# The S5 layer reads the first MLP's rows from SBUF, its input weights are requested inside that MLP, and the MLP's own first weights and input rows are moved in buffers and in order

## The diff under test

S5 reads its row tiles from `facc`, where the first MLP leaves them; the loads into three buffers are gone, and SyncE's other S5 loads come in another order (the tiles that overlap `facc` in SBUF wait until the rows there are normed). S5's input weights are requested by GpSimd once the last table of the preparation is written, ahead of the MLP's last residual additions; the first gain row is requested by SyncE likewise. In GLA the last three normed rows (positions 14, 15 and 16) get buffers of their own in `qin` and `kin`, so their squares do not wait for an earlier store. The residual addition of row 16 goes from GpSimd to VectorE. The first up block is requested in two halves, at steps 12 and 13; the second up block and the first two down blocks are requested behind the barrier, once parts of the MLP's rows have arrived.

```diff
--- before.py
+++ after.py
...
@@ -307,6 +306,8 @@
         m.S0bf = [sb(f"S0bf{i}", [128, H, DV], BF16) for i in range(2)]
         m.xin = m.xt + m.xr + [x[:, :, :].rearrange("p h v -> p (h v)") for x in m.S0]
         m.identf = m.E[:, 0, 0:128]
+        spare = [x[:, 2 * i:2 * i + 2, :].rearrange("p h t -> p (h t)") for x, i in ((m.qin[0], 0), (m.qin[0], 1), (m.kin[0], 0))]
+        m.hm = [m.hn[k % 2] if k < HM[14] else spare[k - HM[14]] for k in range(17)]
         m.xrow = [m.xr[p % 2] if p < 15 else m.xt[p % 2] for p in range(17)]
         m.oTs = sb("oTs", [128, 8, 64], F32)
         m.T = sb("T", [128, H, DV], F32)
@@ -428,7 +429,7 @@
     def store_hm(p):
         k = HM[p]
         sp.wait_ge(s.hn, hm_done(p))
-        sp.dma_start(out=rows_of(p, "xh_"), in_=m.hm[k % 2][0:rows_at(p), :]).then_inc(s.hm_out[k % 2], 16)
+        sp.dma_start(out=rows_of(p, "xh_"), in_=m.hm[k][0:rows_at(p), :]).then_inc(s.hm_out[k % 2], 16)
 
     load_x(0)
     sp.dma_start(out=m.ident[:], in_=T["ident_bf"]).then_inc(s.const_in, 16)
@@ -781,10 +782,10 @@
             act.wait_ge(s.x_in[p % 2], x_again(p))
         else:
             act.wait_ge(s.xo, p + 1)
-        if k >= 2:
+        if 2 <= k < HM[14]:
             act.wait_ge(s.hm_out[k % 2], 16 * (k // 2))
         src = m.xt[p % 2] if p < HM_FIRST else m.xrow[p]
-        act.activation(out=m.hm[k % 2][0:n, :], in_=src[0:n, :], func=AF.Square, scale=1.0 / 32, accum_out=m.stat3[0:n, k % 4:k % 4 + 1]).then_inc(s.presq, 1)
+        act.activation(out=m.hm[k][0:n, :], in_=src[0:n, :], func=AF.Square, scale=1.0 / 32, accum_out=m.stat3[0:n, k % 4:k % 4 + 1]).then_inc(s.presq, 1)
 
     for p in range(6):
         prenorm(p)
...
@@ -1054,6 +1055,9 @@
     for h in range(H):
         dve.tensor_scalar(out=m.T[:, h, :], in0=m.T[:, h, :], scalar1=m.lfin[:, h, 0:1], scalar2=None, op0=ALU.mult).then_inc(s.Tfin, 1)
     postnorm(16)
+    dve.wait_ge(s.ring_dve, RING.emptied(("op", 16)))
+    dve.wait_ge(s.x_in[0], x_again(4) + 16)
+    dve.tensor_tensor(out=m.xrow[16][:, :], in0=m.ntmp[:, :], in1=m.xrow[16][:, :], op=ALU.add).then_inc(s.xo, 1)
     hm_scale(15)
     hm_scale(16)
     bar.close(dve, 1)
@@ -1161,10 +1165,9 @@
             turned(t + 1)
         if t + 11 <= TILES:
             rstd_pre(t + 11)
-        if t == 12:
+        if t in (12, 13):
             pool.wait_ge(s.ring_full, RING.full(("q", 3, 3)))
-            load_wu(0)
-            load_wu(1)
+            load_wu(0, t - 12)
         for p in hm_slot(t):
             hm_rstd(p)
     rstd_post(13)
@@ -1174,14 +1177,10 @@
     rstd_o(16)
     residual(14)
     hm_rstd(13)
-    pool.wait_ge(s.ring_full, RING.full(("v", 15, 1)))
-    load_wd(0)
-    load_wd(1)
     rstd_post(15)
     residual(15)
     hm_rstd(14)
     rstd_post(16)
-    residual(16)
     hm_rstd(15)
     hm_rstd(16)
     bar.close(pool, 1)
@@ -1543,7 +1542,7 @@
 
     return 16 * sum(len(BLK_ROWS[i]) for i in range(bi % 3, bi + 1, 3))
 
-def mlp_sp(sp, T, m, s, bar, L, src, dst, hsrc=None):
+def mlp_sp(sp, T, m, s, bar, L, src, dst, hsrc=None, late=None):
     def load_x(k):
         j = x_slot(L, k)
         sp.dma_start(out=m.xt[j][0:ROWS[k % 17][1], :], in_=src(k % 17)).then_inc(s.xt_in[j], 16)
@@ -1561,6 +1560,8 @@
         load_x(k)
     if L == 0:
         prep_sp_jobs(sp, T, m.q, s.q)
+        prep_close_sp(sp, s.q)
+        late()
     for i in range(17):
         sp.wait_ge(s.xo, 17 * L + i + 1)
         sp.dma_start(out=dst(i), in_=m.facc[0:ROWS[i][1], i, :]).then_inc(s.y_out[i % XT], 16)
@@ -1568,8 +1569,6 @@
             load_x(17 + i + XT)
     for i in range(XT):
         sp.wait_ge(s.y_out[i], 16 * len(range(i, 17, XT)) * (L + 1))
-    if L == 0:
-        prep_close_sp(sp, s.q)
 
 def x_slot(L, k):
 
@@ -1722,8 +1721,8 @@
     norm(16)
 
 def mlp_weights(pool, T, m, s, L):
-    def load_wu(b):
-        for k0 in (0, 4):
+    def load_wu(b, part=None):
+        for k0 in (0, 4) if part is None else (4 * part,):
             pool.dma_start(out=m.wu[b % 2][:, k0:k0 + 4, :], in_=w_chunks(T["w_up"][L][:, b * 512:(b + 1) * 512], k0, 4)).then_inc(s.wu_in[b % 2], 16)
 
     def load_wd(b):
@@ -1731,10 +1730,15 @@
 
     return load_wu, load_wd
 
-def mlp_pool(pool, T, m, s, L):
+def mlp_pool(pool, T, m, s, L, late=None):
     load_wu, load_wd = mlp_weights(pool, T, m, s, L)
     if L == 0:
+        pool.wait_ge(s.hin_in[2], hin_count(2))
+        load_wd(0)
         prep_pool_setup(pool, m.keep, m.q, s.q, 0)
+        pool.wait_ge(s.hin_in[1], hin_count(4))
+        load_wu(1)
+        load_wd(1)
         prep_pool_setup(pool, m.keep, m.q, s.q, 1)
     for b in range(NSB):
         pool.wait_ge(s.psu, UPS * L + 20 * (b + 1))
@@ -1747,6 +1751,10 @@
         if L == 0:
             for job in prep_share(2 * b + 1):
                 prep_job(pool, m.q, s.q, job)
+    if L == 0:
+        pool.wait_ge(s.q.job_out, 32 * 2 * PARTS)
+        pool.wait_ge(s.q.tab_out, 16 * PARTS)
+        late()
     for i in range(17):
         n = ROWS[i][1]
         pool.wait_ge(s.normed, 17 * L + i + 1)
@@ -1790,8 +1798,8 @@
         m.Ug = m.Us[0:16, :].rearrange("p (g r c) -> p g r c", g=NG, r=4)
         m.zs = m.Us[32:48, :].rearrange("p (t d) -> p t d", t=4)
         m.win = sb("win", [128, 8, D], BF16)
-        m.xt = [sb(f"xs{i}", [128, D], F32, AT["ac2"] + 4096 * i) for i in range(3)]
-        m.hn = [sb(f"hs{i}", [128, D], BF16, AT["ac2"] + 12288 + 2048 * i) for i in range(2)]
+        m.x = mm.facc
+        m.hn = [sb(f"hs{i}", [128, D], BF16, AT[n]) for i, n in enumerate(("gA1", "gB1"))]
         m.wa, m.wb = m.win, sb("wb", [128, 8, D], BF16, AT["ac2"])
         m.gain = sb("gain", [128, D], F32)
         m.eps = mm.eps
...
@@ -1841,11 +1848,13 @@
     s.xr_in, s.xr_out = [sem(f"sxr_in{i}") for i in range(3)], [sem(f"sxr_out{i}") for i in range(3)]
     return s
 
-def s5_sp(sp, T, m, s, bar, src):
-    def load_x(p):
-        i = a_tile_of(p)
-        sp.dma_start(out=m.xt[p % 3][0:ROWS[i][1], :], in_=src(i)).then_inc(s.x_in[p % 3], 16)
-
+def s5_sp_gain(sp, T, m, s):
+    def late():
+        sp.dma_start(out=m.gain[:], in_=bc_rows(T["g_pre_mix"][1:2, :])).then_inc(s.gpre_in, 16)
+
+    return late
+
+def s5_sp(sp, T, m, s, bar):
     def load_W2(j):
         sp.dma_start(out=m.W2[j % 3][:, :, :, :].rearrange("p a b n -> p a (b n)"), in_=T["w2_dr"][j]).then_inc(s.W2_in[j % 3], 16)
 
@@ -1869,31 +1878,22 @@
         for r in range(8):
             sp.dma_start(out=m.D[j % 2][16 * r:16 * r + 16, :, :], in_=rows.rearrange("g c x -> c g x")[:, :, 16 * r:16 * r + 256]).then_inc(s.D_in[j % 2], 16)
 
-    sp.dma_start(out=m.gain[:], in_=bc_rows(T["g_pre_mix"][1:2, :])).then_inc(s.gpre_in, 16)
-    for p in range(17):
-        if p >= 3:
-            sp.wait_ge(s.hn, p - 2)
-        load_x(p)
-        if p == 2:
-            sp.dma_start(out=m.h0[:, :, :, :], in_=T["s5h0"]).then_inc(s.par_in, 16)
-            sp.dma_start(out=m.dI[:, :, :], in_=T["s5dI"]).then_inc(s.par_in, 16)
-        if p == 4:
-            load_W2(0)
-            load_X(0)
-        if p == 8:
-            load_X(1)
-            load_W2(1)
-        if p == 9:
-            sp.wait_ge(s.us_out, 16)
-            for t in range(4):
-                sp.dma_start(out=m.Us0[:, 3 - t, :], in_=T["us_dr"].rearrange("(b t) d -> t b d", t=4)[t]).then_inc(s.us_in, 16)
-        if p == 10:
-            load_tab(0)
-        if p == 12:
-            load_tab(1)
-            load_W2(2)
-        if p == 14:
-            turn_K(0)
+    sp.dma_start(out=m.h0[:, :, :, :], in_=T["s5h0"]).then_inc(s.par_in, 16)
+    sp.dma_start(out=m.dI[:, :, :], in_=T["s5dI"]).then_inc(s.par_in, 16)
+    load_W2(0)
+    load_W2(1)
+    load_tab(0)
+    sp.wait_ge(s.hn, 2)
+    load_X(0)
+    sp.wait_ge(s.hn, 3)
+    load_X(1)
+    sp.wait_ge(s.hn, 8)
+    sp.wait_ge(s.us_out, 16)
+    for t in range(4):
+        sp.dma_start(out=m.Us0[:, 3 - t, :], in_=T["us_dr"].rearrange("(b t) d -> t b d", t=4)[t]).then_inc(s.us_in, 16)
+    load_tab(1)
+    load_W2(2)
+    turn_K(0)
     sp.wait_ge(s.hn, 17)
     sp.dma_start(out=m.gain[:], in_=bc_rows(T["g_post_mix"][1:2, :])).then_inc(s.gains_in, 16)
     for j in range(-1, PARTS - 1):
@@ -2154,10 +2154,9 @@
     def rstd(p):
         i = a_tile_of(p)
         n = ROWS[i][1]
-        act.wait_ge(s.x_in[p % 3], 16 * (p // 3 + 1))
         if p >= 2:
             act.wait_ge(s.psT, p - 1)
-        act.activation(out=m.hn[p % 2][0:n, :], in_=m.xt[p % 3][0:n, :], func=AF.Square, accum_out=m.stat[0:n, p % 4, 0:1]).then_inc(s.sumsq, 1)
+        act.activation(out=m.hn[p % 2][0:n, :], in_=m.x[0:n, i, :], func=AF.Square, accum_out=m.stat[0:n, p % 4, 0:1]).then_inc(s.sumsq, 1)
         act.wait_ge(s.sumsq, p + 1)
         act.activation(out=m.stat[0:n, p % 4, 1:2], in_=m.stat[0:n, p % 4, 0:1], func=AF.Sqrt, scale=1.0 / D, bias=m.eps[0:n, 0:1]).then_inc(s.std, 1)
 
@@ -2266,7 +2265,7 @@
         dve.wait_ge(s.std, p + 1)
```

(21 more changed lines are left out.)

## The program it belongs to

```python
def _trunk(x, gla_h0, s5_h0_re, s5_h0_im, prm):
    for i in range(DEPTH):                      # DEPTH = 2
        j = i // N_MIXERS
        h = _rmsnorm(x, prm['g_pre_mix'][i])
        if i % N_MIXERS == 0:
            m, st = _gla_mixer(h, gla_h0[j], ...)
        else:
            m, sr, si = _s5_mixer(h, s5_h0_re[j], s5_h0_im[j], ...)   # begins with u = h @ w_in
        x = x + _rmsnorm(m, prm['g_post_mix'][i])
        h = _rmsnorm(x, prm['g_pre_mlp'][i])
        f = jnp.square(jax.nn.relu(h @ prm['w_up'][i])) @ prm['w_down'][i]
        x = x + _rmsnorm(f, prm['g_post_mlp'][i])
```

## The kernel as it stood

| | |
|---|---|
| time before, median of 3 runs | 1878.1 us (1875.15 to 1879.26) |
| profiled execution: its own time, and the span of its slowest core | 1874.59 us, 1873.0 us |
| spans of the eight cores in it | 1851.9 to 1873.0 us |
| mean granted TensorE clock of the cores in it | 0.932 to 0.941 of full speed |
| TensorE matmuls busy | 1622.9 us (87%) |
| VectorE, ScalarE, GpSimd busy | 867.6 us (46%), 784.6 us (42%), 761.7 us (41%) |
| stages by the chain of waits | GLA to about 484 us, first MLP to about 1002 us, S5 and then the second MLP to the end |
| share of the chain by engine | TensorE 70%, VectorE 9%, ScalarE 5%, DMA 5%, "issue" 5%, GpSimd 3% |

### Its profile

The page is one execution under the profiler, slowest core; times in us unless marked ns, Lnnn a source line. Parts: engine busy times, 40 slices in busy tenths (PEclk is TensorE's granted clock), DMA queues, the critical chain, the costliest instruction groups (busy, mean ns, idle before and its releaser), DMA issues.

```text
span 1873.0 us, 28870 instructions; the slowest of 8 cores (1851.9 to 1873.0 us)
## 1 busy us (share of the span) xinstructions
PE 1622.9 (87%) x9472; PEld 813.7 (43%) x9472; DVE 867.6 (46%) x1133; ACT 784.6 (42%) x1543; POOL 761.7 (41%) x722
## 2 busy tenths in 40 slices
PE   2878787986499999999991897989899999999996
PEld 1434333433244444444450354534444455444443
DVE  4455546644201766653343338945550323443235
ACT  4245445544255322443541344524346343223453
POOL 2064445775347768766433003445540000000034
PEclk8789888998799999999996897989999999999998
DMA  9932223574703342433357548553731221222145
GB/s 188 196 94 101 91 90 107 174 185 112 223 1 58 73 96 62 103 75 74 102 169 199 170 99 195 144 127 118 167 132 26 43 46 24 45 34 35 23 158 180
DMA packets 105791, 203.30 MB, mean 109 GB/s; under 512 B 10144, under 2 KB 54320, under 8 KB 105648
## 3 DMA queue, kind: packets, MB, share of 16 engines
q1 hardware_dynamic: 70704, 148.84, 25.5%
q0 software_dynamic: 33712, 48.29, 17.2%
q10 hardware_dynamic: 1232, 4.33, 0.6%
HBM read 187.84 MB, written 61.87 MB: 133 GB/s over the span
## 4 chain that ended last, share of the span: by engine, by line
PE 70%; DVE 9%; issue 5%; ACT 5%; DMA 5%; POOL 3%; SPq 1%; POOLq 0%; ACTq 0%; DVEq 0%
PE psd_m L1628 25%; PE psu_m L1608 22%; PE ring_g L552 5%; PE big_s L2109 4%; PE ring_g L541 3%; PE ring_g L628 3%; PE big_s L1976 2%; DMA win_s<-s_w_in 2%; DMA xh_p<-hn_g 1%; DVE hn_m L2372 1%; DVE mt_s L2365 1%; DMA S_g<-xp 1%; DVE hs_s L2269 1%; PE big_s L2060 1%; PE big_s L2058 1%
## 5 line engine op out<-in xcount | busy, mean ns | idle before, releaser
L1717 DVE TENSOR_TENSOR facc_m<-psd_m,facc_m 128x1024 f32<-128x1024 f32 (+1 forms) x204 | 249.8, 1224 | 525.4 <-PE psd_m L1628 525.3
L1608 PE MATMUL psu_m<-hT_m,wu_m 128*128 128x424 bf16 (+4 forms) x2560 | 467.1, 344 | 14.0 <-ACT ar_m L1660 13.7
L1628 PE MATMUL psd_m<-wd_m,aT_m 128*128 128x512 bf16 (+1 forms) x2176 | 476.6, 380 | 2.8 <-ACT facc_m L1674 2.6
L1660 ACT ACTIVATE ar_m<-psu_m 128x424 bf16<-128x424 f32 (+4 forms) x320 | 166.2, 522 | 452.9 <-PE psu_m L1608 450.6
L1608 PEld LDWEIGHTS psu_m<-hT_m,wu_m 128*128 128x128 bf16 x2560 | 249.0, 99 | 229.3 <-issue 25.1
L1628 PEld LDWEIGHTS psd_m<-wd_m,aT_m 128*128 128x128 bf16 (+1 forms) x2176 | 212.1, 99 | 262.5 <-issue 43.5
L1651 ACT ACTIVATE aT_m<-ar_m 128x424 bf16<-128x424 bf16 (+4 forms) x320 | 168.1, 546 | 1.7 <-ACT qtab_m L1427 1.7
L1755 POOL TENSOR_TENSOR facc_m<-facc_m,xt_m 128x1024 f32<-128x1024 f32 (+1 forms) x34 | 79.9, 2351 | 149.8 <-DVE facc_m L1707 149.8
L1378 POOL TENSOR_TENSOR qar_m<-qar_m 128x512 bf16<-128x512 f32 x64 | 83.3, 1302 | 55.6 <-DMA xb_dr<-qar_m 28.2
L1727 POOL DMA_DIRECT2D wu_m<-w_up x32 | 24.7, 776 | 173.6 <-PE psu_m L1608 170.3
L628 PE MATMUL ring_g<-wout_g,oT_g 128*128 128x512 bf16 (+1 forms) x272 | 70.9, 420 | 20.1 <-DVE qin_g L904 5.2
(11 more groups left out here) (349 smaller groups left out, 2305.8 us busy)
## 6 DMA issues: line engine op xcount, KB each, us to landing
wu_m<-w_up POOLq DMA_DIRECT2D x32, 512.0 KB, 8.0
wd_m<-w_down POOLq DMA_DIRECT2D x16, 1024.0 KB, 11.4
xr_g<-xp SPq DMA_DIRECT2D x17, 512.0 KB, 4.8
S_g<-sg SPq DMA_DIRECT2D x16, 512.0 KB, 4.0
glas<-S_g SPq DMA_DIRECT2D x16, 512.0 KB, 4.0
xt_m<-xa_p SPq DMA_DIRECT2D x16, 512.0 KB, 5.3
xb_p<-facc_m SPq DMA_DIRECT2D x16, 512.0 KB, 3.4
xs_s<-xb_p SPq DMA_DIRECT2D x16, 512.0 KB, 4.6
```

The source lines that it names most:

```text
L1608: ins = pe.matmul(m.psu[k % 2][:, 0:n], lhsT=m.wu[w % 2][:, kc, f % 4 * 128:(f % 4 + 1) * 128], rhs=m.hT[:, kc, t0:t0 + n], start=(kc == 0 ...
L1628: ins = pe.matmul(m.psd[kd % 2][0:n, half * 512:(half + 1) * 512], lhsT=a_rows(m, b, bi, f, i), rhs=m.wd[(b + f // 4) % 2][:, f % 4, half ...
L1660: act.activation(out=m.ar[k % 2][:, 0:n], in_=m.psu[k % 2][:, 0:n], func=AF.Relu).then_inc(s.relu, 1)
L1717: dve.tensor_tensor(out=m.facc[0:n, i, :], in0=m.psd[kd % 2][0:n, :], in1=m.facc[0:n, i, :], op=ALU.add).then_inc(s.f, 1)
```

## A guess before measuring

TensorE is busy 87% of the span, so time can only be won where it idles. 25 us at S5's entry plus 15 us at GLA's end make 40 us off 1878.1 us: 1838 us, between 1828 and 1850 us.

## Measured

Faster: a run takes 2.3% less time than it did.

The changed kernel takes 1836.3 us (median of 6 runs); the kernel before, timed beside it, takes 1876.93 us. The ratio is 0.9772, with a 95% interval of 0.9751 to 0.9794: between 39 and 47 us less, and 43 us by the ratio itself (0.0228 x 1877). The prediction was 1838 us, in a range of 1828 to 1850 us. (The ratios in this document leave out executions in the chip's slower state; medians printed beside them are of all runs.)

What follows compares the result with a forecast made beforehand.

Steps and rivals of the forecast that it cites:

- First term: Between first MLP and S5: with weights and rows on chip at the barrier, S5's first product starts 25 us earlier.
- The step that S5's input products keep their pace: Front of S5, paced by norming and transposing row tiles: should keep its pace, so no gain counted.
- Second term: GLA's end: own buffers remove the 8.78 us buffer wait at 468 us; last store near 472 instead of 484 us, 12 us.
- Third term: GLA: halving requests at step 12 shortens the 10.86 us buffer wait at 407 us; 4 us counted, as TensorE has other work.
- 1 us given back: Entry of the first MLP: the first down block now comes beside the MLP's first inputs, costing 1 us.
- The rival: MLP's first blocks or S5's middle: late weights or reordered table loads hold TensorE over 40 us; about 1885 us, slower with 0.02.

## Review

### Why the prediction was right

**The main cause of the 43 us is that S5's input weights no longer start their transfer behind the barrier.** Before, they were requested at 1002.4 us and took 29.37 us, with TensorE idle. With this one part put back into the changed kernel, the gap from the MLP's last product to S5's first grew from 18.8 to 37.0 us and the kernel took 1853.7 us instead of 1836.3 us (0.9902 of the kernel before, instead of 0.9772).

**First term: 25 us at the entry of S5, counted as the weights' transfer less about 6 us for the first tile's norm and transposes.** Measured are 23.1 us (41.9 to 18.8 us, median of the cores; 44.0 to 18.8 us on core 5, which the forecast was worked out for). The two parts can be told apart, as each was put back alone. With the rows on chip but the weights requested behind the barrier the gap is 37.0 us, 4.9 us less than before; with the weights early but the rows loaded from DRAM it is 22.6 us, 19.3 us less; with both it is 18.8 us. The rows help even while the weights are late, which the forecast did not count: without the row loads beside them the weights landed in 22.4 us instead of 27.2 us (medians of the cores). The 6 us left are as forecast: on core 5 the last store ends at 979.3 us and the first product starts about 6 us later. The rest of the 18.8 us is the tail of the MLP: last norm, residual addition, store, barrier.

**The step that S5's input products keep their pace was slightly wrong: they got 3.4 us shorter** (77.8 to 74.4 us). What changed is a collision between VectorE and GpSimd, and what TensorE's clock does behind it. The timeline of core 5 before, and behind it two stretches of time with what each engine was busy in them; the third figure from the end is TensorE's granted clock (1.00, then 0.50 of full speed):

```profile
1064.29 3.59 POOL L2413 COPY Us_s<-z_s 16x4096 bf16<-16x4096 bf16 x1 [38.32 <-DMA z_s<-us_dr]
1064.38 4.57 DVE L2269 SCALAR_TENSOR_TENSOR hs_s<-xs_s,stat_s,gain_s 128x1024 bf16<-128x1024 f32 x1
...
1069.21 0.71 PE L1966 MATMUL psT_s<-ident_g,hs_s 128*128 128x128 bf16 x8 [2.98 <-DVE hs_s L2269]
...
1060.00:1069.60 9.60, 6.07 (x38) 2.86 (x37) 7.43 (x7) 4.82 (x9) 3.59 (x1) 1.00 0.48 153
1069.60:1073.00 3.40, 3.40 (x12) 1.22 (x10) 1.91 (x3) 0.00 (x0) 0.00 (x0) 0.50 0.64 172
```

of core 7 before:

```profile
1043.62 1.28 DVE L2269 SCALAR_TENSOR_TENSOR hs_s<-xs_s,stat_s,gain_s 128x1024 bf16<-128x1024 f32 x1
1043.70 4.65 POOL L2413 COPY Us_s<-z_s 16x4096 bf16<-16x4096 bf16 x1 [36.93 <-DMA z_s<-us_dr]
```

and of core 5 after:

```profile
1016.86 3.59 POOL L2417 COPY Us_s<-z_s 16x4096 bf16<-16x4096 bf16 x1 [30.74 <-DMA z_s<-us_dr]
...
1019.58 1.95 DVE L2268 SCALAR_TENSOR_TENSOR hs_s<-facc_m,stat_s,gain_s 128x1024 bf16<-128x1024 f32 x1
```

A scaling that takes 1.28 us otherwise took 4.57 us when it began 0.09 us after a GpSimd copy of 3.59 us had begun: it ended 1.07 us behind the copy. Where the scaling began first, by 0.08 us on core 7, it kept its 1.28 us and the copy took 4.65 us instead, which TensorE did not feel. Before, six of the eight cores have a scaling of 3.3 to 4.6 us, and their input products take 76.1 to 80.3 us; the two cores without one (longest scaling 1.29 us) take 74.0 and 74.8 us. After, no scaling is longer than 1.95 us and all cores take 74.2 to 74.8 us. With only the rows put back through DRAM, seven cores collide and take 76.3 to 80.2 us, and the eighth takes 74.4 us. So the missing loads as such are not the cause, as this eighth core has them.

After, the copy begins 30.7 to 31.7 us behind the first product, and the scalings that still meet it meet its last microsecond. Whether the row loads or the order of SyncE's other loads moved it there was not told apart, as both were put back together. The Trainium skill, in "SBUF — State Buffer", section "SBUF: two separate sides", says that VectorE and GpSimd have one pair of SBUF ports in common, taken as an exclusive lock for a whole instruction by whichever starts first, and that a VectorE operation with two SBUF inputs is among those that want it against a GpSimd operation that reads SBUF; the trace agrees, with the 4.57 us and the 4.65 us above.

**Second term: 12 us at GLA's end, for the second wait for a buffer.** This step was right in kind and too large. From the start of the last output product to the first load of the MLP's rows it is 24.5 us before and 17.6 us after: 6.9 us. The last store does land 12.6 us earlier (480.3 to 467.7 us, medians of the cores), but 5.2 us of that belong to the first wait, further up. The forecast gave the last output product no part in what is left once the wait is gone; instead it became the path, with its norm, residual, square, scaling and store behind it. Put back alone, the two old buffers lengthen this stretch by 3.4 us, and the old requests for the MLP's weights by 2.0 us, as the last stores then go beside those transfers (on core 5 the last one takes 7.34 us with them, 3.39 us without). The residual on VectorE was not put back alone; it and the spread between executions have the remaining 1.5 us.

**Third term: 4 us for the first wait, less 1 us given back.** This was about right. GLA's last output product starts 5.2 us earlier (458.8 to 453.6 us), and with the old requests put back it starts at 458.1 us again, with a store of 10.88 us that ScalarE waits for. The requests are what makes the store slow: between 395 and 425 us the stores of normed rows took 10.0 us before, 9.9 us with the old requests put back, and 3.4 us after (medians over all cores). The 1 us was not taken: from the first load of the MLP's rows to the first up product it is 13 to 14 us in both kernels. It also rested on a misread row: the transfer of 6.74 us that was taken for the last of the MLP's inputs (`qar_m<-s5B`) is a load for S5's tables, and it landed at 499.7 us on core 5, when the first up product had begun at 498.6 us.

The forecast was thus good for the mechanism of both places, and closer in its number than its steps deserve. GLA's side gave 11.7 us instead of 15, and the entry of S5 gave 23.1 us instead of 25; the 3.4 us of S5's input products, which nobody forecast, made up for most of that, and this was luck. Together it is 38.2 us by the medians of the cores, against 40 forecast. The two profiled executions differ by 38.5 us; the rest of the 43 us timed is not to be found in them. The rival, that weights requested late would hold TensorE in the MLP's first blocks, or reordered loads in S5's middle, did not come true: from first up to first down product it is 35.5 us against 35.2 us, the MLP from there on is 0.8 us shorter, and S5's middle takes 131.5 us against 131.4 us.

### What to carry to other kernels

Where a stage's weights are requested behind a barrier, price the change by what else must happen ahead of the first product: here the 29 us transfer hid nothing but 6 us of norm, and moving the request into the stage before was worth 18 to 19 us, four to five times as much as keeping the rows on chip (4 to 5 us). Where bulk transfers run beside small stores that a buffer waits for, move or split the bulk before adding buffers: taking the weights' requests away from the stores gave 6.4 us at the MLP's first product here, the buffers alone 3.4 us of a stretch. And after taking a wait off a path, ask which chain was second, for that one sets what is left.

### What the runs showed of the hardware

- Cores of one execution, with the same program, reach the end of GLA 10 us and more apart (446.7 to 457.2 us after, 453.4 to 463.6 us before), and it is not the same cores each time. The median of the cores repeats better: the first up product came at 479.6, 481.0 and 481.8 us in three kernels with the same code up to there.
- A VectorE scaling with two SBUF inputs that starts after a GpSimd copy has begun is held until the copy is done (4.57 us instead of 1.28 us); if it starts first, the copy is held (4.65 us instead of 3.59 us). Here 0.1 us decided which, and with it about 2 to 3 us of TensorE's time.
- An idle stretch of TensorE can cost more than itself: behind 2.98 us of it, on one core, the granted clock was 0.50 of full speed (1.2 GHz) for 3.4 us, and the two tiles there took 1.5 us longer; behind 2.86 us on another core it stayed at full speed.
- 256 KB stores from SBUF to DRAM took 3.4 us as the median, and 10.0 us where four requests of weights (512 KB written each) had been made in a row.
- The same 4 MB of weights took 27.2 us behind the barrier beside row loads and 22.4 us without them (medians of the cores, from the second of two requests to its landing). Inside the MLP it took 24.3 us, where no product waited for it.
